# Where the first mixer's late modulation sums stand in VectorE's program order

**Profiler page.** The page is one execution under the profiler, slowest core; times in us unless marked ns, Lnnn a source line. Parts: engine busy times, 40 slices in busy tenths (PEclk is TensorE's granted clock), DMA queues, the critical chain, the costliest instruction groups (busy, mean ns, idle before and its releaser), DMA issues. The chain is left out here.

```text
span 4118.3 us, 50129 instructions
## 1 busy us (share of the span) xinstructions
PE 3655.4 (89%) x17647; PEld 3038.4 (74%) x17647; DVE 2632.1 (64%) x5013; ACT 1553.7 (38%) x2760; POOL 607.0 (15%) x508
## 2 busy tenths in 40 slices
PE   3887899999888888998997988987887999999998
PEld 2656787788766677777785845667887888888887
DVE  6766424577666653247775655559996767777777
ACT  3344434332234443433223433432286333333332
POOL 2100000101030000011011200043300223322222
PEclk8999999999999999999998988999998999999999
DMA  6332122355221112224451200022346788888887
GB/s 245 108 96 67 35 77 82 114 192 207 79 82 42 54 31 67 72 86 160 175 202 64 75 6 6 12 95 90 94 177 261 279 306 294 314 294 302 298 307 267
DMA packets 180822, 598.68 MB, mean 145 GB/s; under 512 B 18944, under 2 KB 55552, under 8 KB 177280
## 3 DMA queue, kind: packets, MB, share of 16 engines
q1 hardware_dynamic: 129488, 409.78, 28.1%
q0 software_dynamic: 51120, 186.14, 12.9%
HBM read 559.15 MB, written 36.70 MB: 145 GB/s over the span
## 5 line engine op out<-in xcount | busy, mean ns | idle before, releaser
L389 PE MATMUL ps<-mix_w,mix_h 128*128 128x384 f32 (+1 forms) x2304 | 537.1, 383 | 55.7 <-DVE mix_h L1103 22.7
L3189 PE MATMUL ps<-peer_v,peer_coef 128*128 128x512 f32 x2304 | 544.7, 392 | 26.8 <-DVE peer_coef L3304 15.8
L389 PEld LDWEIGHTS ps<-mix_w,mix_h 128*128 128x128 f32 x2304 | 424.7, 196 | 160.7 <-issue 51.0
L3189 PEld LDWEIGHTS ps<-peer_v,peer_coef 128*128 128x128 f32 x2304 | 431.9, 188 | 116.9 <-issue 16.0
L3178 PE MATMUL ps<-peer_h,peer_u 128*128 128x384 f32 x2208 | 401.1, 336 | 3.7 <-PEq L102 3.7
L3178 PEld LDWEIGHTS ps<-peer_h,peer_u 128*128 128x128 f32 x2208 | 389.0, 188 | 10.9 <-issue 4.0
L1259 PE MATMUL ps<-mlp_coef,mlp_v 128*128 128x512 f32 x1536 | 354.0, 391 | 24.4 <-DVEq L1375 24.4
L1259 PEld LDWEIGHTS ps<-mlp_coef,mlp_v 128*128 128x128 f32 x1536 | 290.3, 189 | 85.7 <-DVEq L1375 25.3
L1248 PE MATMUL ps<-mix_h,mlp_u 128*128 128x512 f32 x1344 | 310.6, 392 | 18.3 <-DVEq L1364 18.3
L1248 PEld LDWEIGHTS ps<-mix_h,mlp_u 128*128 128x128 f32 x1344 | 253.9, 189 | 72.7 <-DVEq L1364 19.5
L823 DVE TENSOR_TENSOR mix_w<-mix_raw,mix_w 128x1024 fp32r<-128x1024 f32 (+1 forms) x136 | 153.3, 1143 | 238.7 <-ACT mix_w L612 238.7
(11 more groups left out here) (553 smaller groups left out, 6551.7 us busy)
## 6 DMA issues: line engine op xcount, KB each, us to landing
peer_raw_v<-in_v_tiles SPq DMA_DIRECT2D x128, 512.0 KB, 10.2
peer_raw_u<-in_u_tiles SPq DMA_DIRECT2D x104, 512.0 KB, 11.6
mlp_tiles<-in_w_ada POOLq DMA_DIRECT2D x96, 512.0 KB, 4.6
mix_raw<-in_w_rest SPq DMA_DIRECT2D x68, 512.0 KB, 3.6
mlp_raw_v<-in_w_down SPq DMA_DIRECT2D x16, 2048.0 KB, 8.1
mlp_raw_u<-in_w_up SPq DMA_DIRECT2D x56, 512.0 KB, 9.3
mix_raw<-in_w_a SPq DMA_DIRECT2D x48, 512.0 KB, 3.7
expert_weights<-peer_table SPq DMA_DIRECT2D x6, 4096.0 KB, 12.3
```

What stands on the lines that cost most here:

```text
L389: last = pe.matmul(proj(u, n_cols), M.H[:, x, k, b * P:(b + 1) * P], V.w[:, y, i % SLOTS_W, k % 2 * n_cols:(k % 2 + 1) * n_cols], start=k ...
L3189: last = pe.matmul(bank(M.ps, 2 * b + half), Q.coef[:, x, t % 4, b * P:(b + 1) * P], Q.v[:, y, t % 4, half * BANK:(half + 1) * BANK], star ...
```

**Timings so far.**

| what | value |
|---|---|
| time, median of 3 runs (range) | 4124.31 us (4115.85 to 4124.42) |
| the profiled execution's own time | 4120.0 us |
| its span | 4118.3 us |
| mean granted TensorE clock | 0.953 |
| busy: TensorE, VectorE, ScalarE, GpSimd | 89%, 64%, 38%, 15% |
| late sums (32) on VectorE, first and last start | 79.9 and 343.9 us, median 1.22 us each |
| VectorE's idle time before late sums, ended by their transfer | 18.9 us, 5 times |

**Task.**

```python
mod = (cond @ ada_w[l] + ada_b[l])[:, None, :]
shift_m, scale_m, gate_m, shift_f, scale_f, gate_f = jnp.split(mod, 6, axis=-1)
h = rms_norm(x, norm_mix_g[l]) * (1.0 + scale_m) + shift_m
proj = h @ w_in[l]
...
qa = apply_rope(rms_norm(qa..., qk_gain_a[l, 0]), cos, sin)   # ka, qb, kb alike
oa = diff_attention(qa, ka, va, lam)
...
x = x + gate_m * y
```

**Patch.** The late sums start at half step 7 instead of 1, go on in every odd half step to 67, with one more at 66, and stand behind the rotation in every half step (before, those of half steps below 20 stood ahead of it). The loads of their tiles move in the queue accordingly. The buffers of the late tiles lie where the fifth head's output is written, so ScalarE waits for the last sum before that write.

```diff
+LATE_AT = sorted([*range(7, 68, 2), 66])
+
+
 def late_after(n):
 
     opens = {i + RAWS: j for j in range(HALVES) for i in due(j)}
-    return max(i for i in range(4, GATE_TILE) if i < 5 or opens.get(i, 0) <= 2 * n - 1)
+    return max(i for i in range(4, GATE_TILE) if i < 5 or n and opens.get(i, 0) <= LATE_AT[n - 1])
...
                         act.wait_ge(o_turned, h + 1)
+                        if late_sums and h == 4:
+                            act.wait_ge(late_used, late_sums)
                         act.activation(V.oa[:, h], bank(M.ps, 6), ACT.Identity,
...
                 for i in due(j):
                     low(i)
-                if odd and j < 20 and done < late_sums:
-                    late_sum(done)
-                    done += 1
                 for u in chained(j):
                     unit_rope(u)
...
-                if odd and j >= 20 and done < late_sums:
+                if done < late_sums and j == LATE_AT[done]:
                     late_sum(done)
                     done += 1
```

**After the run.** New time over old: 0.9978, so close to no change.

The changed kernel took 4110.86 us (median of 12 runs, 4099.80 to 4120.54), the kernel before, run beside it, 4123.05 us (12 runs, 4113.88 to 4126.84). The ratio is 0.9978, 95% interval 0.9967 to 0.9988: faster by about 9 us, with 5 to 14 us inside the interval; the two medians are 12.2 us apart.

A forecast was written before the change was run, and what follows sets the result against it. The prediction took VectorE's program order in the first mixer to decide when TensorE goes on. Its terms, -13.5 + 2.1 + 4.3 = -7 us, went with a forecast of 4117.5 us, range 4110 to 4125.

The forecast's parts named there:

- the chain of eight rotations: First mixer, VectorE: with three of four modulation sums later, the rotations can start about 13.5 us earlier.
- a sum behind the rotation costs its own time: First mixer's units: a sum costs about 1.14 us instead of 0.44, three times before the eighth unit: 2.1 us lost.
- TensorE at the attention about 11 us earlier: First mixer: TensorE, with less work than VectorE there, reaches the attention about 11 us earlier.
- the three sums at half steps 65 to 67: Later in the mixer: three delays of 1.06 us and about 1 us of transfer waiting give back some 4.3 us.
- The sum of -7 us: First mixer in total: -13.5 + 2.1 + 4.3 = -7 us.
- The strongest way to slower: First units: weight tiles GpSimd splits pace them, the 12 us idle only moves; about 4132 us; chance of slower 0.07.

**Why the prediction was right, and where its sizes were off.**

The kernel before lost its time in VectorE's program order: four late modulation sums stood ahead of the first unit's square sum, three of them waiting 3.5 to 3.8 us each for a transfer, so that a square ready at 84.98 us was summed at 98.49 us and TensorE stood idle for 12.34 us. With one sum ahead, the square was summed at 85.07 us and TensorE waited 0.36 us. This is the main cause of the gain, and the runs isolate it: with the sums begun later but still ahead of the rotation the eighth unit's square sum came 11.2 us earlier than before; with the sums moved behind the rotation but begun as early as before it came 2.2 us later. Such differences count each trace from the mixer's first matmul (62.24 us before, 61.92 us after).

Step by step:

- The prediction said that the chain of eight rotations starts 13.5 us earlier. The first square sum moved from 98.49 to 85.07 us, 13.1 us earlier.
- It said that a sum behind the rotation costs its own time, 0.7 us more than one ahead of it, three times: 2.1 us. Units with a sum went from 4.32 to 5.02 us; moving the sums behind the rotation alone cost 2.2 us. This was met. Beside the later start the place cost less: with the sums ahead of the rotation there, one of the three waited 0.75 us for its transfer, and the three units took 1.0 us less than in the change, not 2.1.
- It expected TensorE at the attention about 11 us earlier; it was 9.5. This term was mis-sized because the first unit became slower: from its square sum to the next one it took 7.02 us after (85.07 to 92.09) and 5.53 us before (98.49 to 104.02). The earlier start brings it under GpSimd's splitting of weight tiles, for which the prediction's sum had no term, as all engines' timeline of the changed kernel shows:

```profile
79.38 8.09 POOL L365 TENSOR_TENSOR mix_w<-mix_raw,mix_w 128x1024 fp32r<-128x1024 f32 x3 [2.81 <-ACT mix_w L615]
...
86.36 1.12 DVE L122 TENSOR_TENSOR mix_work<-mix_rs 128x8 f32<-128x8 f32 x1 [0.61 <-ACT mix_rs L651]
...
87.66 2.40 POOL L365 TENSOR_TENSOR mix_w<-mix_raw,mix_w 128x1024 fp32r<-128x1024 f32 x1 [0.20 <-ACT mix_w L615]
87.72 2.36 DVE L124 TENSOR_SCALAR mix_work<-mix_work 128x8 f32<-128x8 f32 x1
```

  Two instructions of 8 elements per partition, 0.17 us each where GpSimd is idle, took 1.12 and 2.36 us: they end at 87.48 and 90.08 us, where GpSimd's own end (79.38 + 8.09 = 87.47, 87.66 + 2.40 = 90.06). The Trainium skill's page "SBUF — State Buffer", section "Who interferes with whom", says that VectorE and GpSimd share a port pair that is held for a whole instruction, and counts an instruction with two inputs in SBUF, or a `tensor_scalar`, among those that can block. The trace agrees: both kinds are here, and both waited for GpSimd's end. Together they took 3.14 us more than 0.17 us each; before, one instruction of this unit (128x128, beside a GpSimd instruction) took 1.94 us against 0.29 us in the next unit, 1.65 us more, and 3.14 - 1.65 is the 1.5 us. In the other kernels with the early start the unit took 5.90 us (sums ahead of the rotation), 6.82 us (last three sums left out) and 7.67 us (loads at their old places), with the first of the two stretched by 0.5 to 1.6 us there and a different second one each time, always beside an instruction of GpSimd's. No run took the clash away; that it makes up the 1.5 us is read from the trace.

- It said that the three sums at half steps 65 to 67 give back 4.3 us, 1 us of it waiting for the last transfer behind the mask and the rest three equal delays of 1.06 us. From the scores of half step 65 to the transposition of half step 68 TensorE took 15.83 us before, 19.88 us in the changed kernel and 15.71 us with those three sums left out, so they cost 4.1 to 4.2 us there; at the mixer's end, leaving them out gained 3.2 us, known only to about 1 us. The size was met, but partly by luck, since its parts were others: the first two sums cost 1.1 us together and the last 3.0 us. VectorE waited for no transfer there. ScalarE waited 4.58 us for the last sum, because the fifth head's output is written over the late tile, and TensorE 3.23 us for ScalarE. The wait stood in the diff and was not priced.
- The sum of -7 us for the mixer measured -6.1 us (at the MLP's first matmul with its u weights): the head start was nearly 2 us smaller than its terms gave, and the loss behind it, 9.5 - 6.1 = 3.4 us for 4.3, made up half of that. The measured ratio means 9 us, with 5 to 14 us in its interval, so the mixer's 6.1 us lie inside it. The profiled executions differ by 10.2 us; the remaining 3.8 us arise from the second mixer's first matmul on, which runs the same program in both. There the traces of the five kernels that compute the same took from 2944 to 2957 us (before 4118.3 - 1167.32 = 2951.0; the change 4108.1 - 1160.95 = 2947.2; sums ahead of the rotation 4102.5 - 1158.44 = 2944.1; sums behind the rotation but begun as before 4126.5 - 1169.76 = 2956.7; old places in the queue 4111.1 - 1160.79 = 2950.3). The 3.8 us are within that spread and are not shown to belong to the change. So of the 12.2 us between the medians only the mixer's 6.1 us are traced to the change, and the rest stays open.
- The strongest way to slower, that the weight tiles pace the first units, did not come about. TensorE waited 0.36 us for the first rotated tile, and for tiles that GpSimd had split 1.46 and 3.55 us in the next 40 us, where it had waited 1.45 and 3.56 us before. With the loads put back where they were, so that weight tiles waited again for late sums, the eighth square sum stood where the change has it (62.15 and 62.16 us from the first matmul).

The predicted 4117.5 us and the measured 4110.86 us thus agree in cause and direction, with two terms mis-sized: the head start (11 us expected at the attention, 9.5 found) and the give-back (4.3 expected, 4.1 to 4.2 found on the spot and 3.2 at the mixer's end, by another wait). The measured time is 0.86 us above the lower end of the range, 4110 us, and beyond what the mixer explains. The prediction held a change within 0.2% for likelier (0.53) than faster (0.40); the ratio came out at 0.22%, with 0.12 to 0.33% in its interval, so on which side of 0.2% the change lies is not settled.

**What to carry to other kernels.**

Work that nobody needs soon, put first in an engine's program order, delays all that follows, above all when it waits for a transfer: look for an engine that waits for data while another's first result has been ready for long. When such work is moved, price its new place by what shares it (a buffer that is overwritten, an engine on the same port), and prefer slots where it hides behind another engine's answer. Here the later start earned the time, and the place behind the rotation gave some of it back: 2.2 us when the place alone was moved, about 1.0 us beside the later start.

**What the runs showed of the hardware.**

VectorE's program order is visible as a queue: a sum whose input was ready 13.5 us earlier was not begun. The Trainium skill's page "PSUM — Partial Sum Buffer", section "Engine vs sequencer instructions", calls the queues of ScalarE, VectorE and GpSimd strict FIFO; the trace agrees, with that sum begun at 98.49 us behind four late sums.

Not expected was how much the clock scatters a chain of equal length: with the eighth square sum at the same place, the 18 matmuls behind TensorE's wait of about 3.6 us took 5.92 us (granted clock 0.72) in one kernel and 6.86 us (0.61) in another. A difference of about 1 us at one point of TensorE's timeline was therefore not read as an effect; VectorE's square sums, from the second unit on, agreed to 0.1 us between the kernels where the theory had them equal; the first ones still differed by up to 0.8 us.
